# A two-layer hybrid attention and expert trunk: first front chunk used in f32, layer loop written out, weight halves in two pieces

**Profile.** The page is one execution under the profiler, slowest core; times in us unless marked ns, Lnnn a source line. Parts: engine busy times, 40 slices in busy tenths (PEclk is TensorE's granted clock), DMA queues, the critical chain, the costliest instruction groups (busy, mean ns, idle before and its releaser), DMA issues.

```text
span 1601.4 us, 22887 instructions
## 1 busy us (share of the span) xinstructions
PE 1465.2 (91%) x9278; PEld 809.0 (51%) x9278; DVE 550.7 (34%) x714; ACT 472.3 (29%) x576; POOL 2.3 (0%) x7
## 2 busy tenths in 40 slices
PE   5999998999999989889679999989999999898895
PEld 4678677853344323323266785877434343333331
DVE  5639756640111011011165486557401110011002
ACT  6558755430000000000074586653300000000000
POOL 0000000000000000000000000000000000000000
PEclk9999999999999999999979999999999999999998
DMA  9624643879999999999937156457799999999994
GB/s 305 223 106 164 222 159 131 343 275 389 426 429 425 428 428 428 427 428 426 403 115 263 58 207 214 155 194 307 276 428 426 429 426 427 429 426 429 427 428 177
DMA packets 88048, 512.52 MB, mean 320 GB/s; under 512 B 13136, under 2 KB 13264, under 8 KB 63104
## 3 DMA queue, kind: packets, MB, share of 16 engines
q1 hardware_dynamic: 87360, 508.88, 78.6%
q10 hardware_dynamic: 576, 2.10, 0.3%
HBM read 509.92 MB, written 1.05 MB: 319 GB/s over the span
## 4 chain that ended last, share of the span: by engine, by line
PE 65%; DMA 21%; issue 5%; DVE 4%; ACT 3%; SPq 1%; DVEq 0%; ACTq 0%
PE bank L929 27%; PE bank L625 18%; PE bank L641 9%; DMA ring<-in_w_e_gate 8%; DMA area<-in_w_e_gate 7%; DMA ring<-in_w_e_down 4%; PE bank L916 3%; DMA area<-in_w_e_up 3%; PE bank L596 2%; PE bank L890 2%; ACT ring L1008 1%; PE bank L824 1%; DVE ring L443 1%; PE bank L794 1%; PE bank L723 1%
## 5 line engine op out<-in xcount | busy, mean ns | idle before, releaser
L929 PE MATMUL bank<-ring,area 128*64 128x512 f32 x1952 | 432.4, 595 | 35.6 <-DMA ring<-in_w_e_down 15.1
L625 PE MATMUL bank<-xT,ring 128*128 128x256 f16 x2688 | 303.6, 274 | 9.2 <-ACT area L1083 2.5
L929 PEld LDWEIGHTS bank<-ring,area 128*64 128x64 f32 x1952 | 137.1, 137 | 308.2 <-issue 250.8
L625 PEld LDWEIGHTS bank<-xT,ring 128*128 128x128 f16 x2688 | 262.2, 99 | 47.4 <-ACT lnp L1102 3.7
L443 DVE SCALAR_TENSOR_TENSOR ring<-ring 128x4096 f16<-128x4096 f32 x48 | 212.3, 4423 | 91.1 <-ACT ring L1008 91.0
L929 PE MATMUL bank<-area 128*64 128x512 f32 x736 | 166.9, 600 | 18.0 <-DMA area<-in_w_e_up 7.6
L1628 DVE TENSOR_TENSOR area<-bank,area 128x512 f32<-128x512 f32 x32 | 22.1, 691 | 465.6 <-PE bank L929 465.6
L1008 ACT ACTIVATE ring<-ring 128x4096 f16<-128x4096 f32 x48 | 173.4, 3612 | 24.3 <-PE bank L625 20.1
L1614 DVE TENSOR_TENSOR x_nat<-x_nat,bank 128x512 f32<-128x512 f32 x64 | 41.4, 682 | 263.1 <-PE bank L916 263.1
L929 PEld LDWEIGHTS bank<-area 128*64 128x64 f32 x736 | 52.8, 138 | 122.7 <-issue 98.0
L641 PE MATMUL bank<-ring,xT 128*128 128x512 f16 x480 | 104.3, 379 | 0.0
(11 more groups left out here) (182 smaller groups left out, 929.0 us busy)
## 6 DMA issues: line engine op xcount, KB each, us to landing
ring<-in_w_e_down SPq DMA_DIRECT2D x42, 2048.0 KB, 33.4
ring<-in_w_e_gate SPq DMA_DIRECT2D x40, 2048.0 KB, 34.0
ring<-in_w_e_up SPq DMA_DIRECT2D x40, 2048.0 KB, 33.0
ring<-in_w_in SPq DMA_DIRECT2D x38, 2048.0 KB, 7.9
area<-in_w_e_gate SPq DMA_DIRECT2D x18, 2048.0 KB, 31.9
area<-in_w_e_up SPq DMA_DIRECT2D x14, 2048.0 KB, 25.8
area<-in_w_e_down SPq DMA_DIRECT2D x14, 2048.0 KB, 35.6
spare<-in_w_e_up SPq DMA_DIRECT2D x10, 2048.0 KB, 37.7
```

Of the source, the lines that this page charges most:

```text
L625: mm = pe.matmul(bank[:, b, half * TOK:(half + 1) * TOK], w[:, wi, k, col:col + P], rhs[:, k, xi, :], start=(k == 0 and n == 0), stop=(k = ...
L929: mm = pe.matmul(bank[n * SLOTS:(n + 1) * SLOTS, b, :], lhs(k), weights(c, kk)[:, n * 512:(n + 1) * 512], start=(k == 0), stop=(k == KT - 1))
```

**Timings so far.**

| What | Value |
|---|---|
| Time, median of 3 (lowest to highest) | 1602.73 us (1601.77 to 1603.5) |
| The profiled execution: its own time, its span | 1603.14 us, 1601.4 us |
| Busy in the span: TensorE, VectorE, ScalarE | 1465.2, 550.7, 472.3 us |
| Chain that ended last: PE, DMA, issue, DVE, ACT | 65%, 21%, 5%, 4%, 3% |
| Front chunk 0 of layer 0: load issued, landed | 12.2, 20.4 us |
| Its split in the chain: ScalarE high half, VectorE low half | 3.63, 4.44 us |
| v of layer 0 (L641, 96 matmuls): start, time in the chain | 51.53, 20.72 us |
| r of layer 0 (L625, 192 matmuls): start | 72.25 us |

**Reference program.**

```python
for i in range(DEPTH):                    # DEPTH = 2, x is 256 tokens x 1024
    h = x @ w_in[i]                       # q, k, v, r (GLA), a (decay), q, k, v (dilated), two gates
    log_a = log_sigmoid(a_g @ w_alpha_up[i] + b_alpha[i]) / 16
    o = gla_chunked(q_g, k_g, v_g, log_a) # 4 heads, chunks of 64 tokens
    y_gla = (rms_norm(o) * gla_norm[i] * silu(r_g)) @ w_gla_o[i]
    y_att = dilated_branch(q_d, k_d, v_d, positions) @ w_att_o[i]   # rotary, 3 groups of 8 heads
    mix = (sigmoid(g_gla) * y_gla + sigmoid(g_att) * y_att) @ w_out[i]
    x = layer_norm(ALPHA * x + mix)
    x = layer_norm(ALPHA * x + grouped_moe(x))   # 16 experts, 2 chosen per token
```

**Modification.** The beginning: x is loaded ahead of the tables, in two halves; chunk 0 comes in two halves and is multiplied as it is, in f32, with an f32 copy of the transposed x; q and k come ahead of a and z; tables and small parameters are loaded between the front chunks, and the rotary tables are computed later, inside layer 0. The layer loop is written out, so that layer 1 has the same order. ScalarE makes chunk 3's high half between z and the rest of the decay chain. In the attention loop the halves of most chunks are made in two pieces, in two successive units.

```diff
 @block.sync
-            sp.dma_start(cst[:, :], constants).then_inc(tables_landed, 16)
-            ...
-            with sp.Fori(0, DEPTH) as layer:
+            sp.dma_start(cst[:, 0:P], constants[:, 0:P]).then_inc(ident_landed, 16)
+            for t in range(TT):
+                sp.dma_start(x_nat[:, t, :], x[0, t * P:(t + 1) * P, :]).then_inc(x_landed[t], 16)
+            for layer in range(DEPTH):
+                ...
+                    if c == 0:
+                        sp.dma_start(staged(c)[:, 0:4, :], src[:, 0:4, :]).then_inc(first_rows, 16)
+                        sp.dma_start(staged(c)[:, 4:8, :], src[:, 4:8, :]).then_inc(landed[0], 16)
+                    else:
+                        sp.dma_start(staged(c, width), src).then_inc(landed[c % STAGES], 16)
+                    if layer == 0:
+                        tables(c)
 @block.tensor
+                def first_chunk():
+                    for half in range(2):
+                        ...
+                        for j in range(2):
+                            for i in range(2):
+                                m = (2 * j + i) * P
+                                for k in range(4 * half, 4 * half + 4):
+                                    mm = pe.matmul(bank[:, 4 + j, i * TOK:(i + 1) * TOK], staged(0)[:, k, m:m + P],
+                                                   x_f32[:, k, :], start=(k == 0 and i == 0),
+                                                   stop=(k == KT - 1 and i == 1))
+                first_chunk()
+                pe.wait_ge(act_done, A("x_hi"))
+                pe.wait_ge(dve_done, D("x_lo"))
+                arrived(1)
+                ended("k0", two_tiles(6, parts(1), 0, xT))
+                ended("k1", two_tiles(7, parts(1), 1, xT))
                 pe.wait_ge(dve_done, D("wa"))
                 ...
+                decay_inputs(0)
+                decay_inputs(1)
-                for c in range(2):
-                    arrived(c)
-                    for j in range(2):
-                        ended(f"{'qk'[c]}{j}", two_tiles(4 + 2 * c + j, parts(c), j, xT))
 @block.scalar
-                x_high("xT")
-                high(0)
+                for t in range(TT):
+                    act.wait_ge(*Pn(f"xT{t}0"))
+                    act.activation(x_f32[:, 0:4, t * P:(t + 1) * P], quads(t), ACT.Copy).then_inc(act_done, 1)
+                ...
+                act.activation(xT[:, :, 0, :], x_f32, ACT.Copy, scale=X_SCALE).then_inc(act_done, 1)
+                high(1)
+                high(2)
                 act.wait_ge(*Pn("a"))
                 act.activation(aT, bank[0:RANK, 2, 0:TOK], ACT.Copy, scale=UNSCALE).then_inc(act_done, 1)
-                high(1)
                 ...
+                high(3)
                 act.wait_ge(act_done, A("z1"))
                 act.activation(lb, zb, ACT.Abs).then_inc(act_done, 1)
                 ...
-                high(2)
                 ...
-                high(3)
                 high(4)
                 ...
                     if j == 1:
                         high(7)
+                if layer == 0:
+                    rope_tables()
                 ...
-                    if i in (4, 8, 12, 16):
-                        high(17 + i // 4)
+                    if i in (4, 5, 8, 9, 12, 13):
+                        high_half(17 + i // 4, i % 4)
+                    if i == 16:
+                        high(21)
 @block.vector
+                low(dve, before, 1)
+                low(dve, before, 2)
+                ...
+                low(dve, before, 3)
                 ...
                 dve.wait_ge(act_done, A("soft"))
                 ...
-                low(dve, before, 3)
+                low(dve, before, 4)
                 ...
+                if layer == 0:
+                    rope_tables()
-                    if i in (1, 5, 9, 13):
-                        low(dve, before, 17 + i // 4)
+                    if i % 4 in (1, 2):
+                        low_half(dve, layer, 17 + i // 4, i % 4 - 1)
```

More of the change, by code:

```diff
@@ L178 @@
 PE_PLAN = Plan([(name, 0 if name in LAST_JOB else 1) for name in
-    [f"xT{t}{c}" for t in range(TT) for c in range(2)] + ["a", "z0", "z1"]
-    + [f"{n}{j}" for n in "qk" for j in range(2)] + [f"v{c}{t}" for c in range(2) for t in range(TT)]
+    [f"xT{t}{c}" for t in range(TT) for c in range(2)] + ["q0", "q1", "k0", "k1", "a", "z0", "z1"] + [f"v{c}{t}" for c in range(2) for t in range(TT)]
     + [f"r{j}" for j in range(4)] + ["ks0", "ks1", "att0", "att1"]
@@ L194 @@
 ACT_PLAN = Plan(
-    [(f"xT{t}{c}", 1) for t in range(TT) for c in range(2)]
+    [("xT00", 1), ("xT10", 1), ("x_hi", 1)]
     + [("aT", 1), ("z0", 2), ("z1", 2), ("soft", 3), ("decay", 3)]
@@ L236, with first_halves @@
 PRODUCTS = ((0, 0), (0, 1), (1, 0))
+HIGH_HALVES, LOW_HALVES = (18, 19, 20), (17, 18, 19, 20)
+def first_halves(which, layer, c):
+    return layer * len(which) + which.index(c) + 1
 PAIR_ORDER = [("gate", 0), ("up", 0), ("gate", 1), ("down", 0), ("up", 1), ("down", 1)]
@@ L373, in halves @@
             return bank[:, b, :].rearrange("p (c t) -> p c t", c=2)
-        tables_landed = sem("tables_landed")
-        setup_landed = sem("setup_landed")
+        ident_landed = sem("ident_landed")
+        x_landed = [sem(f"x_landed{t}") for t in range(TT)]
+        const_landed, positions_landed = sem("const_landed"), sem("positions_landed")
+        router_landed = sem("router_landed")
+        first_rows = sem("first_rows_of_chunk0")
         small_landed = sem("small_landed")
-        small_ready = sem("small_ready")
         ln1_landed = sem("ln1_landed")
@@ L439, in low @@
         def low(dve, before, c):
-            dve.wait_ge(hi_done, before + (c + 1))
+            dve.wait_ge(hi_done, before // FRONT_CHUNKS * SPLIT + c)
             w = parts(c)
@@ L444, in low, with low_half @@
                                            in1=w[:, 0, :, :], op0=ALU.mult, op1=ALU.subtract).then_inc(split_done, 1)
+        def low_half(dve, layer, c, half):
+            if c not in HIGH_HALVES:
+                dve.wait_ge(hi_done, layer * SPLIT + c)
+            elif half == 0:
+                dve.wait_ge(hi_first, first_halves(HIGH_HALVES, layer, c))
+            else:
+                dve.wait_ge(hi_done, layer * SPLIT + c)
+            ks = slice(4 * half, 4 * half + 4)
+            w = parts(c)
+            nc.vector.scalar_tensor_tensor(out=w[:, 1, ks, :], in0=staged(c)[:, ks, :], scalar=W_SCALE,
+                                           in1=w[:, 0, ks, :], op0=ALU.mult, op1=ALU.subtract)\
+                .then_inc(split_done if half else lo_first, 1)
         w_in_v = w_in.rearrange("l (k p) c -> p l k c", p=P)
@@ L477, in _, with tables @@
             sp.reg_mov(passes_reg, 0)
-            sp.dma_start(cst[:, :], constants).then_inc(tables_landed, 16)
[L479 to L487, removed]
-            with sp.Fori(0, DEPTH) as layer:
-                before = sp.snap(layer * FRONT_CHUNKS)
+            sp.dma_start(cst[:, 0:P], constants[:, 0:P]).then_inc(ident_landed, 16)
+            for t in range(TT):
+                sp.dma_start(x_nat[:, t, :], x[0, t * P:(t + 1) * P, :]).then_inc(x_landed[t], 16)
+            def tables(step):
+                if step == 2:
+                    for dst, src in small_params(0):
+                        sp.dma_start(dst, src).then_inc(small_landed, 16)
+                    sp.dma_start(cst[:, P:CONST_W], constants[:, P:CONST_W]).then_inc(const_landed, 16)
+                elif step == 4:
+                    sp.dma_start(cos[:, :].bitcast(I32), positions[0:1, :].partition_broadcast(P)
+                                 .rearrange("a o e -> a (o e)")).then_inc(positions_landed, 16)
+                elif step == 8:
+                    sp.dma_start(b_r[:, :], b_router.rearrange("(o e) -> o e", o=1).partition_broadcast(P)
+                                 .rearrange("a o e -> a (o e)")).then_inc(router_landed, 16)
+                elif step == 10:
+                    sp.dma_start(w_r[:, :, 0:E], w_router.rearrange("(k p) e -> p k e", p=P)).then_inc(router_landed, 16)
+            for layer in range(DEPTH):
+                before = layer * FRONT_CHUNKS
                 passes = sp.snap(passes_reg)
@@ L495, in _ @@
                         apart(sp)
-                    sp.wait_ge(split_done, before + (c + 1))
-                    src = w[:, bass.ds(layer, 1), :, col:col + width].rearrange("p o k c -> p (o k) c")
-                    sp.dma_start(staged(c, width), src).then_inc(landed[c % STAGES], 16)
+                    elif c == STAGES:
+                        sp.wait_ge(chunk_done, before + (1 + STAGES))
+                    else:
+                        sp.wait_ge(split_done, layer * SPLIT + (c - STAGES))
+                    src = w[:, layer:layer + 1, :, col:col + width].rearrange("p o k c -> p (o k) c")
+                    if c == 0:
```

(144 more changed lines are left out.)

21 lines of the change are left out of this document (8 added, 13 removed), and 1 row of the table DVE_PLAN.

**Effect.** About level: a run takes 0.37% less time than it did.

The kernel after takes 1597.33 us (median of 8 runs, 1594.95 to 1598.36), beside 1603.08 us (8 runs) for the kernel before: a ratio of 0.9963, with a 95% interval of 0.9953 to 0.9972. The forecast was 1599 us from 1602.73, so 4 us less; 5.75 us were won.

The account below looks back on a forecast made before the run. TensorE was taken to bound the front. Layer 0's beginning -1.5, layer 1's +6.5, attention-loop pieces -8 and the written-out loop -1 sum to -4 us, giving 1599 us, from 1590 to 1607.

Parts of the forecast that it names:

- Each whole high half costs TensorE 2.1 us, three times a layer; pieces leave about a third, 8 us won in all: Attention loop: each whole high half costs TensorE 0.46 + 1.64 us; pieces win 4 us a layer, 8 in all.
- q starts at about 9, v near 43: Layer 0's beginning: q starts at about 9 us instead of 28.64, v near 43 instead of 51.5.
- 3 us more for a low clock: Layer 0's q: about 3 us at the lower clock level, on top of 14.4 us for its f32 matmuls.
- v11, v's last quarter, starts 21 us after z, since its bank is freed behind the decay chain and chunk 4's high half: Layer 0: v11 needs v00's bank, copied out late, so it starts 21 us after z instead of 15.6.
- r starts 26 us after v, so layer 0's beginning is 3 us ahead: Layer 0: r starts 26 us after v's start, near 69.5 against 72.25, so 3 us won.
- a way to the slower side: Both layers: bank wait also lowers TensorE's clock and pieces save only half, about 1607 us; chance of slower 0.14.
- The rotary tables on ScalarE take 1.5 us: Layer 0: rotary tables on ScalarE ahead of the ks copies take about 1.5 of the 3 us won.
- In layer 1 r comes 6.5 us later: Layer 1's beginning: slower f32 product, a and z behind k, and the same bank wait delay r about 6.5 us.
- Carried through the expert stage: Expert stage: the 4 us gain carries through, because the stage's stream starts with the front's progress.
- The written-out loop gives about 1 us: Layer loop: writing it out wins about 1 us.

**Why the prediction was right in direction, and where its sizes were off.**

The kernel became 5.75 us faster (1603.08 to 1597.33) because making the f16 halves in two pieces takes the stalls out of both attention loops. With that change alone the kernel took 1590.5 us against 1602.9, 12.4 us less. The rest of the change costs 7.5 us: with the new beginning and whole halves it took 1610.3 us. The two parts sum to 4.9 us, close to the 5.75 of both together. The forecast was 4 us less, 1599, in a range of 1590 to 1607.

- **Each whole high half costs TensorE 2.1 us, three times a layer; pieces leave about a third, 8 us won in all.** Whole halves do hold TensorE up, as forecast, but the term was too small: the loop went from 95.1 to 88.9 us in each layer, 12.4 us in all, and pieces left none of its stalls. The 2.1 us were also read as one cause where there are two. Of 5.4 us of stalls a layer, 1.09, 0.46 and 0.58 stood behind ScalarE's high halves, and 1.64 and 1.65 behind VectorE's low halves. With only the low halves in pieces 5.1 us were won (1597.8 against 1602.9 us), and the high halves' three waits stayed; cutting the high halves too brought the rest. The loop's units took TensorE 3.0 to 5.8 us each; the whole halves took 3.6 and 4.4 us, the pieces 1.9 and 2.3. That the pieces fit into what ScalarE and VectorE have free in a unit is the likely reason; the size of a piece was not varied further.
- **q starts at about 9, v near 43.** Measured 9.88 and 43.8. q's 32 f32 matmuls took 14.05 us, forecast 14.4 and 3 us more for a low clock. The price per matmul was set at 0.45 us from a row where four took 1.99 us, which is 0.50 each; 0.44 was measured. The row behind the 3 us, 24 products in 4.79 us, is 2.0 us above the 2.79 us that they take at the full clock. Those 3 us did not come in q here, but k waited 2.2 us for chunk 1's low half and ran 1.6 us over its 10.64. In the three other kernels with this beginning q took 15.8 to 15.9 us and k 10.64. So v's start was met with parts of the sum off either way.
- **v11, v's last quarter, starts 21 us after z, since its bank is freed behind the decay chain and chunk 4's high half.** Measured 64.62 - 43.65 = 21.0 us. With the bank freed earlier, by copying v's first results out ahead of the decay's exponentials, 6.4 us came back (1590.95 against 1597.33 us), which shows that this wait was real and costly. That kernel is no faster than the one with the pieces alone (1590.5 us).
- **r starts 26 us after v, so layer 0's beginning is 3 us ahead.** This is the step that failed. It took v11 at the full clock. TensorE had stood still for 5.1 us, and v11 ran at a granted clock of 0.64: 8.2 us instead of 5.2. r came 28.9 us after v and 0.6 us later than before, and all that q's start 18.8 us earlier had won was gone. In two other kernels with the same layer 0 up to r, r came 28.5 and 28.6 us after v. The forecast had named the clock, but as a way to the slower side and not in the sum.
- **The rotary tables on ScalarE take 1.5 us.** About 0.3: from the first transpose behind r (93.05 us before, 93.64 after) to the first state update (95.80, 96.70) it was 3.06 us instead of 2.75.
- **In layer 1 r comes 6.5 us later.** 7.5 us, but from other terms: v was forecast 1.1 us later than before and came 1.3 us sooner (37.5 us after the first transpose, against 38.8), and from v to r, forecast 5.4 us longer, it took 29.6 us against 20.7, 8.8 longer, of which 6.3 are the bank wait and 2.5 the lower clock. The bank wait is 1.2 us longer than in layer 0, since a function table load of 1.28 us on ScalarE, which stood at the layer's first copy before, now stands inside the decay chain. With a and z put back ahead of q and k in that layer, and chunk 3's high half behind the decay chain, the kernel took 1592.7 us, v took 20.9 us there and never waited: the new order with chunk 3's high half inside the decay chain is the cause of that wait. Which of the two weighs more no run shows. r was still 5.4 us later than before; 3.5 of these are q and k (26.1 us against 22.6, q in f32 taking 15.8 of them), 1.4 a's later start, and 0.5 the way from a's start to q's.
- **Carried through the expert stage.** It was: 5.4 us ahead at the end of layer 0's loop became 6.2 at layer 1's first transpose, and 5.0 became 5.9 at the end.
- **The written-out loop gives about 1 us.** Not shown. Those last 0.8 and 0.9 us need not be its work: with the pieces alone and the loop over layers left as it was, the same stretches were as short (498.2 and 503.3 us, against 498.2 and 503.6 in the kernel after and 498.9 and 504.5 before). What wins them stays open.

The Trainium skill (FP8 and Floating Point Precision, TensorE Precision Notes) says that true FP32 makes four passes through the array. The trace agrees: 14.05 us for 32 matmuls in f32 is 0.439 us each, and 10.64 us for 96 in f16 is 0.111 us each, 3.96 times. So one f32 product costs 4/3 of three f16 products.

So the total came close because misses cancelled: the pieces won 4.4 us more than forecast, while layer 0's beginning, with the tables, was 2.3 us worse (0.8 us later at the loop's start, where 1.5 us earlier was forecast) and layer 1's 1.0 us worse. With the 0.8 and 0.9 us of the stretches behind the loops, where 1 was forecast, that makes the measured 5.9 us between the spans. That the misses of 4.4 us one way and 3.3 the other nearly cancelled is luck.

**What to carry to other kernels.**

Side work that stands in the way of an engine's queue is worth cutting into pieces over several turns of the loop: 12.4 us came from cutting operations of 3.6 and 4.4 us in two, with the same work done. When a product is moved earlier, look for the chain that used to hide under it, and for what stands behind that chain in the same queue, here the copy that frees a bank. And price a new wait of TensorE with the slower stretch behind it, here 5.1 + 3.0 us. Measure the parts of a change apart: here one part alone (1590.5 us) was faster than the whole (1597.33 us).

**What the runs showed of the hardware.**

- Idle time of TensorE was followed by a lower granted clock: after 5.1 us still, 0.64 over the next 8.1 us; after 6.3 us, 0.68 over 7.5 us; after 3.9 us, 0.72 over 6 us; after 3.4 us once, 1.00. It was not only idle time: once v's first 15.8 us ran at 0.89, though in the 16 us ahead of it no wait was longer than 0.56 us. In products, v11's 24 took 8.22 and 7.70 us against 5.2 at the full level of 2.4 GHz. The Trainium skill (TensorE: Matmul & The Clock Gate, Part 1) describes two levels, 1.2 and 2.4 GHz, where the throttled one is the default and activity lifts it; these rows agree: the 24 products of a took 5.28 us at a granted clock of 0.50, behind a wait of 5.67 us, and 2.79 us at 1.00.
- The same f32 product of q in layer 1 took 16.10, 15.51 and 16.87 us in three kernels with the same instructions there; the granted clock over it was 0.87, 0.90 and 0.83. In layer 0 it took 14.05 us after, and 15.77, 15.80 and 15.92 in the three other kernels with this beginning, though the profile gives a clock of 1.00 over all four. So two single traces can differ by one or two microseconds in such a stretch with nothing changed in it.
- A short operation on ScalarE waited behind the long one ahead of it: before, a whole high half ran from 228.22 us for 3.60 us, the 0.58 us copy behind it started at 231.72, and TensorE waited 1.09 us for that copy. With the low halves alone in pieces, the three waits of this kind stayed at 1.09, 0.45 and 0.57 us, against 1.09, 0.46 and 0.58.
